# Encoder block on eight cores: the last two weight tiles loaded and split in column halves

## What was changed

The host lays out the two tiles by columns: the left 512 columns of both row blocks first, then the right ones. Each is transferred in two halves, in the order left of `f_out4.1`, left of `f_out5.0`, right of `f_out4.1`, right of `f_out5.0`. ScalarE and VectorE split each half by an instruction of its own, the four halves in the same order, with the silu, the gating product and the split of the last hidden group between them; TensorE waits for the half that a product reads. The right halves count on two semaphores that were used once before, for other loads. ScalarE's early load of the square root's table (`root_ahead`) goes behind the last half.

```diff
--- before.py
+++ after.py
@@ -108,6 +108,9 @@
     return t - sum(w < t for w in WHOLE)
 
 
+LAST_TWO = (len(TILES) - 2, len(TILES) - 1)
+
+
 def ended(name):
 
     return GROUPS.index(name) + 1
@@ -465,6 +468,14 @@
             if len(a.shape) >= len(b.shape):
                 return a
             return a.rearrange("p (k n) -> p k n", k=KT)
+
+        right_loaded = (wtail_loaded, gn_loaded)
+
+        def in_halves(a, i):
+
+            if len(a.shape) == 3:
+                return a[:, K4 * i:K4 * (i + 1), :]
+            return a[:, 2 * HALF * i:2 * HALF * (i + 1)].rearrange("p (k n) -> p k n", k=K4)
 
         def columns(u, start, n):
             if u < SOLID_UNITS:
@@ -771,8 +782,13 @@
 
             sp.wait_ge(group_done, ended("turn_p1"))
             sp.dma_start(gn_gain[:, :], gn_rows).then_inc(gn_loaded, 16)
-            for t in range(TILE_AT["q.0"], len(TILES)):
+            for t in range(TILE_AT["q.0"], LAST_TWO[0]):
                 load_tile(t)
+            for t in LAST_TWO:
+                need(sp, group_done, PLAN[t][1])
+                sp.dma_start(in_halves(raw_of(t), 0), in_halves(w2[t, rows_of(t), :], 0)).then_inc(tile_loaded[PLAN[t][0]], 16)
+            for n, t in enumerate(LAST_TWO):
+                sp.dma_start(in_halves(raw_of(t), 1), in_halves(w2[t, rows_of(t), :], 1)).then_inc(right_loaded[n], 16)
 
             for i in range(2):
                 sp.wait_ge(out_done[i], 1)
@@ -1298,12 +1314,16 @@
 
             def down(g, j, i):
                 t = TILE_AT[f"f_out{g}.{j}"]
-                wait_tile(t)
+                in_two = t in LAST_TWO
+                if in_two:
+                    pe.wait_ge(tile_lo, splits_before(LAST_TWO[0]) + 2 * i + LAST_TWO.index(t) + 1)
+                else:
+                    wait_tile(t)
                 for kk in range(2):
                     k = 2 * j + kk
                     rows = rows_of(t)
                     left = (h_hi[rows, g % 2, k, :], h_lo[rows, g % 2, k, :])
-                    mm = three(ps[:, i, :], left, t, D * kk + HALF * i, HALF, g == 0 and k == 0, g == FG and kk == 1)
+                    mm = three(ps[:, i, :], left, t, HALF * (2 * i + kk if in_two else 2 * kk + i), HALF, g == 0 and k == 0, g == FG and kk == 1)
                 return mm
 
             pe.wait_ge(att_scaled, 2)
@@ -1366,6 +1386,15 @@
                 need(act, group_done, high_free)
                 high, raw_tile = high_of(t), raw_of(t)
                 act.activation(like(high, raw_tile), like(raw_tile, high), ACT.Copy).then_inc(tile_hi, 1)
+
+            def half_high(t, i):
+                u, _, use, h, high_free = PLAN[t]
+                if i == 0:
+                    act.wait_ge(tile_loaded[u], 16 * use)
+                    need(act, group_done, high_free)
+                else:
+                    act.wait_ge(right_loaded[LAST_TWO.index(t)], 32)
+                act.activation(in_halves(high_of(t), i), in_halves(raw_of(t), i), ACT.Copy).then_inc(tile_hi, 1)
 
             def high(p, m):
                 act.activation(a_hi[:, m, :], x[:, m, :], ACT.Copy, scale=gain[p][:, m:m + 1]).then_inc(ahi_done, 1)
@@ -1858,11 +1887,13 @@
             for t in range(first, first + 3):
                 tile_high(t)
             high_hidden(FG - 1)
-            tile_high(first + 3)
-            tile_high(len(TILES) - 1)
+            half_high(LAST_TWO[0], 0)
             silu_hidden(FG)
+            half_high(LAST_TWO[1], 0)
+            high_hidden(FG)
+            half_high(LAST_TWO[0], 1)
+            half_high(LAST_TWO[1], 1)
             root_ahead()
-            high_hidden(FG)
 
 
             for i in range(2):
@@ -1882,6 +1913,12 @@
                 dve.wait_ge(tile_hi, splits_before(t) + 1)
                 high, raw_tile = high_of(t), raw_of(t)
                 dve.tensor_tensor(like(low_of(t), high), like(raw_tile, high), f32(like(high, raw_tile)), ALU.subtract
+                                  ).then_inc(tile_lo, 1)
+
+            def half_low(t, i):
+
+                dve.wait_ge(tile_hi, splits_before(LAST_TWO[0]) + 2 * i + LAST_TWO.index(t) + 1)
+                dve.tensor_tensor(in_halves(low_of(t), i), in_halves(raw_of(t), i), f32(in_halves(high_of(t), i)), ALU.subtract
                                   ).then_inc(tile_lo, 1)
 
             def recip(nth, to=slice(0, CH)):
@@ -2500,10 +2537,12 @@
             gate_hidden(FG - 1)
             lows(first, first + 3)
             low_hidden(FG - 1)
-            lows(first + 3, first + 4)
+            half_low(LAST_TWO[0], 0)
             gate_hidden(FG)
-            lows(first + 4, first + 5)
+            half_low(LAST_TWO[1], 0)
             low_hidden(FG)
+            half_low(LAST_TWO[0], 1)
+            half_low(LAST_TWO[1], 1)
 
 
             for i in range(2):
@@ -2731,6 +2770,8 @@
     w2 = np.zeros((len(TILES), P, 4 * HALF), np.float32)
     for t, name in enumerate(TILES):
         w2[t, :, 0:tiles[name].shape[1]] = tiles[name]
+    for t in LAST_TWO:
+        w2[t] = w2[t].reshape(P, 2, 2, HALF).transpose(0, 2, 1, 3).reshape(P, 4 * HALF)
 
     params = np.concatenate(
         [a(n).reshape(KT, P).T for n in ("norm_ffn1", "norm_mix", "norm_ffn2", "norm_final")]
```

## The computation

```
def swiglu(x, w_in, w_out):
    gu = x @ w_in
    g, u = jnp.split(gu, 2, axis=-1)
    return (jax.nn.silu(g) * u) @ w_out
...
        x = x + merged @ w_out[l]
        x = x + 0.5 * swiglu(rmsnorm(x, norm_ffn2[l]), ffn2_w_in[l], ffn2_w_out[l])
    return rmsnorm(x, norm_final)
```

## Where the time went without the edit

| what | value |
|---|---|
| time, median of 3 runs | 965.98 us (964.69 to 984.94) |
| profiled execution, its own time | 946.84 us |
| its span on the slowest core | 945.0 us |
| spans of the 8 cores | 937.2 to 945.0 us |
| TensorE busy (share of the span) | 915.4 us (97%) |
| VectorE, ScalarE busy | 665.5, 452.5 us |
| HBM read | 126.76 MB |

### One profiled run, no edit

One profiled execution on the slowest core, in us unless ns is written; L12 is line 12 of the kernel. 1 busy time (PEld: TensorE's weight loads), 2 busy tenths in 40 slices (PEclk: granted clock), 3 DMA queues, 4 the chain that ended last, 5 costly groups with the idle time before them and its releaser, 6 DMA issues.

```text
span 945.0 us, 10920 instructions; the slowest of 8 cores (937.2 to 945.0 us)
## 1 busy us (share of the span) xinstructions
PE 915.4 (97%) x4153; PEld 747.6 (79%) x4153; DVE 665.5 (70%) x748; ACT 452.5 (48%) x534; POOL 325.7 (34%) x236
## 2 busy tenths in 40 slices
PE   4999999999999999999999999999999999999996
PEld 2688788888888888887778888888988878878885
DVE  3877766666666566666977676748966638689885
ACT  5743333333333333334546556535824435669664
POOL 0123344434434354265787777782000000000000
PEclk9999999999999999999999999999999999999999
DMA  8015324323243234437844526413813255999993
GB/s 256 37 50 157 107 89 123 123 67 123 78 135 101 89 104 134 141 101 227 306 146 177 202 68 212 140 40 129 274 67 134 61 202 186 323 307 310 325 310 113
DMA packets 73379, 148.17 MB, mean 157 GB/s; under 512 B 5232, under 2 KB 37104, under 8 KB 68464
## 3 DMA queue, kind: packets, MB, share of 16 engines
q1 hardware_dynamic: 61008, 135.07, 44.4%
q10 hardware_dynamic: 12320, 12.42, 4.4%
HBM read 126.76 MB, written 20.71 MB: 156 GB/s over the span
## 4 chain that ended last, share of the span: by engine, by line
PE 80%; DVE 4%; DMA 2%; POOL 2%; issue 1%; ACT 1%; ACTq 0%; SPq 0%; DVEq 0%
PE ps L821 53%; PE ps L994 24%; DMA low_plain<-w 1%; POOL lo L2596 1%; PE ps L1020 1%; PE ps L1069 1%; DMA st_b<-win 1%; DVE x L2039 1%; DVE a_lo L1995 0%; DVE t_lo L1995 0%; PE ps L1003 0%; ACT hi L1462 0%; PE ps L1077 0%; DVE lo_b L1930 0%; PE ps L1152 0%
## 5 line engine op out<-in xcount | busy, mean ns | idle before, releaser
L2039 DVE SCALAR_TENSOR_TENSOR x<-ps,x 128x512 f32<-128x512 f32 x140 | 94.3, 687 | 52.5 <-PE ps L821 51.4
L994 PE MATMUL ps<-wt_part,a_hi 128*128 128x512 f32 (+1 forms) x392 | 117.5, 380 | 0.0
L2535 POOL TENSOR_TENSOR gb<-gb,rstd 128x512 f32<-128x512 f32 x20 | 43.2, 2159 | 127.7 <-DVE gb L1958 127.7
L1884 DVE TENSOR_TENSOR wt_part<-wt_raw,wt_part 128x2048 fp32r<-128x2048 f32 (+1 forms) x36 | 80.7, 2255 | 5.5 <-ACT wt_part L1368 5.3
L994 PEld LDWEIGHTS ps<-wt_part,a_hi 128*128 128x128 f32 x392 | 71.1, 188 | 13.7 <-issue 1.1
L994 PE MATMUL ps<-wt_part,a_lo 128*128 128x512 f32 (+1 forms) x200 | 75.4, 377 | 0.0
L1368 ACT ACTIVATE wt_part<-wt_raw 128x2048 fp32r<-128x2048 f32 (+1 forms) x36 | 67.3, 1890 | 15.0 <-DMA wt_raw<-w 11.4
L821 PE MATMUL ps<-t_hi,hi 128*128 128x512 f32 x176 | 69.9, 397 | 4.2 <-DVE x L2039 3.6
L821 PE MATMUL ps<-t_lo,hi 128*128 128x512 f32 x176 | 69.0, 392 | 0.0
L821 PE MATMUL ps<-t_hi,lo 128*128 128x512 f32 x176 | 69.0, 392 | 0.0
L821 PE MATMUL ps<-a_hi,hi_a 128*128 128x512 f32 x160 | 62.3, 390 | 1.4 <-DVE lo_a L1930 1.4
(11 more groups left out here) (388 smaller groups left out, 2310.8 us busy)
## 6 DMA issues: line engine op xcount, KB each, us to landing
wt_raw<-w SPq DMA_DIRECT2D x38, 1024.0 KB, 9.4
st_a<-win SPq DMA_DIRECT2D x21, 512.0 KB, 3.7
st_b<-win SPq DMA_DIRECT2D x21, 512.0 KB, 5.0
b_spill<-diff SPq DMA_DIRECT2D x41, 256.0 KB, 4.8
t_lo<-b_spill SPq DMA_DIRECT2D x20, 512.0 KB, 7.2
low_plain<-w SPq DMA_DIRECT2D x10, 1024.0 KB, 7.9
high_plain<-w SPq DMA_DIRECT2D x9, 1024.0 KB, 15.9
b_spill<-rawv SPq DMA_DIRECT2D x33, 256.0 KB, 5.0
```

Source lines behind the costliest of these rows:

```text
L994: mm = pe.matmul(to if units[b] < SOLID_UNITS else two(to), left[a], columns(units[b], start, n)[rows], start=first and part == 0, stop=la ...
L1884: dve.tensor_tensor(like(low_of(t), high), like(raw_tile, high), f32(like(high, raw_tile)), ALU.subtract).then_inc(tile_lo, 1)
L2039: dve.scalar_tensor_tensor(out=x[:, m, part], in0=ps[:, bank, :], scalar=0.5, in1=x[:, m, part], op0=ALU.mult, op1=ALU.add).then_inc(xacc, 1)
L2535: pool.tensor_tensor(gb[:, R], gb[:, R], rstd[:, R], ALU.mult).then_inc(g2_scaled, 1)
```

## Measured

Change in run time: +1.8%.

| | changed kernel | kernel before |
|---|---|---|
| first comparison, 20 executions each, median | 964.73 us (959.84 to 1035.47) | 965.89 us (945.47 to 986.91) |
| executions by level: up to 950, 959 to 968, 975 to 987, above | 0, 13, 6, 1 | 2, 12, 6, 0 |
| ratio | 1.0179 (1.0144 to 1.0213) | |
| second comparison, on one chip, two series: ratio | 0.9988 (0.9974 to 1.0001) and 0.9988 (0.9965 to 1.0012) | 1.001 (0.9993 to 1.0027) and 0.9998 (0.9979 to 1.0016), against itself |

The medians of the first comparison are 1.2 us apart, and yet its ratio says 1.8% slower; as its interval reaches past 2%, it doesn't decide whether the kernel is slower by that much. The ratio compares only executions that count as undisturbed, and there these were two at about 946 us of the kernel before against eight at 960 to 965 us of the changed one.

A forecast was written before the change was run, and what follows sets the result against it. The prediction took TensorE's end to be bound by two waits, 1.10 and 0.71 us, behind ScalarE and VectorE work on the last weight tile. Removing both saves 1.8 us: 966.0 - 1.8 = 964.2 us, range 959 to 967.

The forecast's parts named there:

- 1.8 us at the end: Kernel's end: with both TensorE waits gone, the last product ends at 937.3 instead of 939.1 us.
- 966.0 - 1.8 = 964.2: Whole kernel: square, root, scale and store move unchanged with the last product, so 966.0 us becomes 964.2.
- within 2%: Whole kernel's time: chance 0.95, against 0.03 faster and 0.02 slower by over 2%.
- The account of the end: After the last weight tile lands: work order on ScalarE and VectorE makes TensorE wait 1.10 and 0.71 us; halves remove both.
- The two waits of TensorE at the end: Before the last hidden group's turn, 1.10 us, and before the closing products, 0.71 us; both were to go.
- the 1.0 and 1.1 estimated: Splitting half of a weight tile: about 1.0 us on ScalarE and 1.1 on VectorE, by halving whole-tile times.
- TensorE then has no gap left: TensorE behind 928 us: no wait remains after the change, so the gain can't exceed 1.8 us.
- The rival named: Last tiles' transfers: each half takes about 3.1 us, last half lands near 935.6, end about 966.2 us; no separate chance given.

## Review

### Why the prediction missed, and where it was right

The forecast was 964.2 us in a range of 959 to 967, from a median before of 966.0 less 1.8 us at the end. The median came out at 964.73 us, inside the range, but the comparison's ratio came out at 1.0179 (1.0144 to 1.0213), slower, against a forecast of a small gain. That the median fell so close is luck: the same changed kernel, run in two later series, had medians of 967.29 and 947.07 us.

**The main cause of the measured 1.0179 is not the change but which executions were compared.** An execution's time is that of its slowest core, and in many executions one or more pairs of cores (0 and 1, 2 and 3, 4 and 5, 6 and 7) run at 0.81 of the clock for some 160 us, as five pairs in three profiles show. With a mean clock of about 0.965 such cores end about 21 us later than those at the full clock, that is above 0.985 (958.3 us in the mean of 74 cores against 937.0 of 70 in the changed kernel's first 20 executions). Of the kernel before, two of the first 20 executions took 945.5 and 946.9 us, as its profiled execution with all cores at the full clock did (946.84); of the changed kernel no execution had all its pairs there, and the eight compared took 960 to 965 us. Like with like, those first executions show no loss: at the level of 959 to 968 us, by their times, 13 of the changed kernel average 962.6 us and 12 of the kernel before 965.1. With 45 of the changed kernel's 80 pairs lowered, four pairs at the full clock come by independent draws in about 0.44 x 0.44 x 0.44 x 0.44 = 4% of executions, an estimate; none in 20 is then no surprise. Run again on one chip where few pairs were lowered, both kernels had executions with all pairs at the full clock (14 of 26 of the changed one, median 946.2 us; 48 of 77 of the one before, median 947.5 us), and the ratio was 0.9988 (0.9974 to 1.0001) and 0.9988 (0.9965 to 1.0012). Both intervals take in 1; the kernel before against itself gave 1.001 and 0.9998. A small effect of the change on how often the clock is lowered isn't excluded (16% of pairs against 13%), but nothing points to one: the unchanged kernel has the same spell of some 160 us in one of its profiles, and in the changed kernel's first profile the spells were over at 656 and 731 us, where the change's first transfer was issued at 919.99 us on the core looked at.

**The step that failed** is the last of the sum, "966.0 - 1.8 = 964.2", with all else unchanged. It took the median of three times for a property of the kernel and put the cores' clock at nothing. The runs showed levels in its place: the kernel before took 945 to 951 us in the 48 later executions with all pairs at the full clock, and some 20 us more with a pair lowered. This could be seen beforehand: the profiled execution's own time, 946.84 us, lay 19 us below that median and eight core spans of 937 to 945 us lay beside it. A difference of 1.8 us can't be read across such levels. The range covered one level only, and 0.95 for "within 2%" left little room for a comparison between two of them.

**The account of the end was right in mechanism.** The two waits of TensorE at the end, 1.10 us for the gating product and 0.71 us for the low half of the last hidden group, were to go when the last two weight tiles are split in halves, and they were gone on all 24 cores of three profiles of the changed kernel. In the profiles, the stretch from the first product of the last three tiles to the last one fell from 11.05 to 8.96 us on core 5, 2.1 us against the 1.8 said. Half a tile's split cost 1.05 us on ScalarE and 1.21 to 1.23 on VectorE, a little more than the 1.0 and 1.1 estimated, and was still in time. On cores at the full clock the whole kernel ended 1.59 us sooner (0.9 to 2.2), 940.50 against 942.09 us.

**What carried it is the split by halves with the small steps between them, not the halved transfers; the silu's place alone did not carry it.** With the silu alone moved ahead of the last tile's whole split the ratio was 0.9997 (0.9983 to 1.001), and cores at the full clock ended 0.7 us sooner (0.1 to 1.3). In its profile the stretch named above took 10.9 to 12.1 us on the five cores at the full clock there, against 10.6 to 11.6 of the kernel before (19 cores of three profiles), since silu and gating product could still stand behind the whole split of the tile before the last. With the tiles transferred whole and only split by halves, both waits were gone on all eight cores, and the stretch took 8.9 to 9.2 us on six at the full clock, like the changed kernel's 8.9 to 9.0 (19 cores of three profiles). Halves and order were not separated further: whole splits with the last group's low half put ahead of the last tile's low part were not run. That a small step has to wait behind a split rests on each engine keeping its order; the Trainium skill says in "TensorE: Matmul & The Clock Gate", section "Architectural detail: the array is 16× 32×32, not 1× 128×128", that "ACT/DVE are strict FIFO". The trace before agrees: the silu's input was there at 928.21 us, but it started at 931.21, behind a split of 1.92 us that it did not need.

**"TensorE then has no gap left" was wrong.** The prediction took the gain to be the whole of the waits at the end. It read core 5, the core that ended last, where the low half of the hidden group before the last, which the first product of the last three tiles needs, came in time. On six of the other cores TensorE already waited 0.40 to 1.44 us for it before, and with the change it waits 0.3 to 3.4 us for it on 20 of 24 cores. It goes back to the landing of the third tile from the end, whose whole split stands ahead of that low half. In the three profiles of the changed kernel ScalarE took up that tile 3.58 to 3.88 us after the tile before it (means over the cores), in five profiles of kernels with whole transfers 3.12 to 3.52 us; some tenths may be given back there, but that wasn't isolated. The rival named, half transfers that last as long as whole ones so that the last half lands too late, did not show: on none of the 24 cores did ScalarE wait for a right half, or TensorE for any half.

### What to carry to other kernels

Before a difference of a few tenths of a per cent is forecast or believed, look at the granted clock of every core in every execution, and compare cores at the same clock; a median over levels, or a best execution that one kernel happened to reach, says more of the clock than of the change. Where two engines split a tile for a third, look at what small, urgent step stands behind the split in their order: halving the split and putting the urgent steps between the halves brought 1.6 us (0.9 to 2.2) where moving one of them alone brought 0.7 us (0.1 to 1.3). Read the waits of all cores, not of the slowest one alone, to see which wait comes next.

### What the runs showed of the hardware

The lowered clock came by pairs. In all 137 executions with a record by core, both cores of a pair were at the full clock or both were below it (548 of 548 pairs); of the 85 cases in which a die had a lowered pair, 59 had only one. Where a profile caught it, the spell at 0.81 lasted some 160 us and began at quite different times: at about 497 and 570 us in two pairs of the changed kernel's first profile, at 679 us in two pairs of its second, at 44 us in a pair of the kernel before. Each time the clock came back to 1.00 with TensorE still fully busy. The Trainium skill, "TensorE: Matmul & The Clock Gate", section "Seeing it yourself", knows a limiter that "takes the whole die to K/N = 13/16", which is 0.8125. The level of 0.81 agrees; the extent does not, since cores 0 and 1 stayed at 1.00 while cores 2 and 3 of their die were at 0.81, and here the measurement decides. That it is the same limiter no run shows.

A wait of TensorE at the end can cost more than its length. On core 2 in the second profile of the changed kernel TensorE stood 3.41 us:

```profile
950.75 0.50 PE L1010 MATMUL ps<-wt_part,h_hi 128*128 128x512 f32 x1 [3.41 <-DVE h_lo L2511]
```

The stretches behind it, with the granted clock as the third number from the end:

```profile
950.00:952.00 2.00, 1.25 (x5) 1.05 (x6) 2.00 (x4) 1.05 (x1) 0.00 (x0) 1.00 0.14 38
952.00:954.00 2.00, 2.00 (x6) 1.58 (x5) 1.28 (x2) 0.00 (x0) 0.00 (x0) 0.52 0.00 1
954.00:956.00 2.00, 2.00 (x8) 1.51 (x7) 0.00 (x1) 0.41 (x2) 0.00 (x0) 0.63 0.00 0
956.00:958.00 2.00, 2.00 (x11) 1.58 (x9) 1.47 (x2) 1.98 (x3) 0.00 (x0) 1.00 0.00 0
```

From 952 us the clock was at about half, 1.2 of the 2.4 GHz, for some 3 us, with work already begun again, and matmuls of 0.39 us took 0.63. In the profile before, core 4 had waited 1.85 us, and its last 18 matmuls took 6.92 us where the other cores took 4.4. The changed kernel had it on 5 of 24 cores, behind waits of 2.06 to 3.41 us, and there the stretch from the first product of the last three tiles to the last took 10.4 to 10.5 us, not 8.9 to 9.0: nearly as much as the change saves. Waits of 2.33 and 2.66 us on two other cores were not followed by it, so what sets it off stays open.
